# A delta head's gated output: the subtraction of its low half issued behind the next level's masked copies

**Profile.** How to read it: one execution, slowest core, us unless ns; L and a number is a source line. 1 busy time by engine, 2 the same in 40 slices (tenths; PEclk the granted TensorE clock), 3 DMA queues, 4 the chain that set the end, 5 groups by cost and what they waited for, 6 DMA issues and landing times. The chain is left out here.

```text
span 2546.0 us, 56136 instructions
## 1 busy us (share of the span) xinstructions
PE 2450.6 (96%) x23072; PEld 2336.7 (92%) x23072; DVE 1340.0 (53%) x2343; ACT 990.6 (39%) x1909; POOL 321.6 (13%) x398
## 2 busy tenths in 40 slices
PE   6999899999999999999989998999999999999998
PEld 5889889999999999989978887899999999999898
DVE  5566652677433434663555666427773343356644
ACT  4555532333234424542355455323332443254422
POOL 1322210000011101110003222100000010012000
PEclk9999999999999999999989999999999999999999
DMA  7111013111234323214221110231113333222122
GB/s 268 45 31 39 31 50 134 42 43 51 101 110 101 87 100 98 65 55 146 92 75 37 39 36 26 75 117 34 51 51 93 86 83 86 79 69 77 54 105 84
DMA packets 55734, 193.86 MB, mean 76 GB/s; under 512 B 9080, under 2 KB 9246, under 8 KB 55376
## 3 DMA queue, kind: packets, MB, share of 16 engines
q1 hardware_dynamic: 40352, 147.34, 17.3%
q0 software_dynamic: 15152, 43.24, 6.3%
HBM read 177.97 MB, written 8.39 MB: 73 GB/s over the span
## 5 line engine op out<-in xcount | busy, mean ns | idle before, releaser
L731 PE MATMUL proj<-h_hi,w_hi 128*128 128x320 f32 x3072 | 740.6, 321 | 7.4 <-DVE h_lo L2096 3.9
L731 PE MATMUL proj<-h_lo,w_hi 128*128 128x320 f32 x3072 | 705.2, 310 | 0.0
L731 PE MATMUL proj<-h_hi,w_lo 128*128 128x320 f32 x3072 | 699.4, 310 | 1.1 <-issue 1.1
L2096 DVE TENSOR_TENSOR w_lo<-raw,w_hi 128x1024 fp32r<-128x1024 f32 x232 | 288.9, 1246 | 521.0 <-ACT w_hi L1542 520.8
L731 PEld LDWEIGHTS proj<-h_hi,w_hi 128*128 128x128 f32 x3072 | 507.0, 189 | 22.4 <-issue 8.0
L731 PEld LDWEIGHTS proj<-h_lo,w_hi 128*128 128x128 f32 x3072 | 517.3, 189 | 0.0
L731 PEld LDWEIGHTS proj<-h_hi,w_lo 128*128 128x128 f32 x3072 | 514.2, 188 | 1.3 <-issue 1.3
L731 PE MATMUL mix<-area 64*64 64x64 f32 (+6 forms) x8176 | 472.2, 237 | 25.7 <-DVE area L2313 12.1
L731 PEld LDWEIGHTS mix<-area 64*64 64x64 f32 (+4 forms) x8176 | 406.5, 140 | 75.0 <-issue 33.9
L1542 ACT ACTIVATE w_hi<-raw 128x1024 fp32r<-128x1024 f32 x232 | 245.8, 1060 | 584.7 <-PE proj L731 382.1
L1542 ACT ACTIVATE area<-mix 128x256 f32<-128x256 f32 (+8 forms) x462 | 189.3, 433 | 626.9 <-PE mix L731 505.1
(11 more groups left out here) (299 smaller groups left out, 2659.0 us busy)
## 6 DMA issues: line engine op xcount, KB each, us to landing
raw<-in_w_in SPq DMA_DIRECT2D x128, 512.0 KB, 3.5
raw<-in_w_mb SPq DMA_DIRECT2D x96, 512.0 KB, 3.5
raw<-in_w_mod POOLq DMA_DIRECT2D x32, 512.0 KB, 4.7
area<-in_bias POOLq DMA_DIRECT2D x64, 128.0 KB, 4.6
raw<-in_w_out SPq DMA_DIRECT2D x16, 512.0 KB, 3.5
out_x<-area SPq DMA_DIRECT2D x10, 512.0 KB, 2.6
merged<-in_w_mod SPq DMA_DIRECT2D x8, 512.0 KB, 11.5
area<-area POOLq DMA_DIRECT2D x64, 64.0 KB, 2.0
```

What stands on the lines that cost most here:

```text
L731: return T.matmul(out, l, r, start=start, stop=stop)
L2096: return V.tensor_tensor(out, a_, b_, op)
```

**Timings so far.**

| what | value |
|---|---|
| median of 3 runs | 2548.55 us (2547.03 to 2548.59) |
| the profiled execution's own time | 2547.58 us |
| its span | 2546.0 us |
| granted TensorE clock, mean | 0.993 |
| PE busy | 2450.6 us, 96% of the span |
| DVE (VectorE) busy | 1340.0 us, 53% |
| ACT (ScalarE) busy | 990.6 us, 39% |
| POOL (GpSimd) busy | 321.6 us, 13% |

**Task.**

```python
sol = lax.linalg.triangular_solve(lower + jnp.eye(CHUNK), rhs, left_side=True, lower=True, unit_diagonal=True)
...
o_f, s_f = gdn_chunked(q, k, v, g_all[0], beta_all[0], s0[:, 0])
o_b, s_b = gdn_chunked(rev(q), rev(k), rev(v), rev(g_all[1]), rev(beta_all[1]), s0[:, 1])
o = rmsnorm(o_f + rev(o_b), norm_g)
y = merge_heads(o) * jax.nn.silu(z.astype(jnp.float32))
...
br = jnp.einsum('blkw,kwd->blkd', ys, p['w_branch'])
```

**Modification.**

`split_y` is cut in two. For the delta heads, `A_out` now makes only the rounded copy `y_hi`; the subtraction that makes `y_lo`, with the signal `A_y`, is issued behind `update(h, 2)` for the heads finished between levels (`h - 1` for h = 1, 2, 3), and at the same place as before for the last head. The other mixers' calls of `split_y` are as they were.

```diff
-            def split_y(h, sig):
+            def split_y_hi(h):
 
                 fence()
                 V.tensor_copy(y_hi[:, h, :], tmp640[:, :])
+
+            def split_y(h, sig, whole=True):
+
+                if whole:
+                    split_y_hi(h)
                 fence()
                 tt(y_lo[:, h, :], tmp640[:, :], y_hi[:, h, :].bitcast(f32), ALU.subtract).then_inc(sig.sem, sig.step)
@@ A_out(h, at)
-                    split_y(h, A_y)
+                    split_y_hi(h)
@@ for h in range(HEADS)
                     if h:
                         A_out(h - 1, psum_a[int(h == HEADS - 1)])
                     update(h, 2)
+                    if h:
+                        split_y(h - 1, A_y, False)
                     if more:
                         A_convolve(h + 1, 0)
                     update(h, 3)
@@ after the scan of the last head
                 A_out(HEADS - 1, M)
+                split_y(HEADS - 1, A_y, False)
                 argument_rest()
```

**Effect.** About level: a run takes 0.24% less time than it did.

| kernel | median | runs | lowest to highest |
|---|---|---|---|
| before | 2545.12 us | 21 | 2540.22 to 2548.59 us |
| changed | 2539.12 us | 21 | 2535.41 to 2541.16 us |

The changed kernel takes 0.9976 of the time before, 95% interval 0.997 to 0.9982: 6.0 us less between the medians. The median before is now one of 21 runs; the 2548.55 us that stood over the first table was one of three. The profiled executions have spans of 2546.0 and 2537.3 us; their time on record is 2547.58 and 2538.86 us.

A forecast was written before the change was run, and what follows sets the result against it. TensorE was taken to bound the kernel, but the chain of matmul, masked copies and next matmul the last delta head's solve. Savings of 2.23 and 2.22 us, about 4.4 us, took 2548.55 to 2544.1 us, range 2541.8 to 2547.0.

The forecast's parts named there:

- the copies start when the cast ends: Last delta head, level 2: copies put ahead of the subtraction can start at about 315.5, the second direction's at about 316.5.
- 0.36 us of idle time stays: Last delta head: TensorE still idles 0.36 us, as at levels whose copies stand directly behind their products.
- The term for this, 2.23 + 2.22 = 4.4 us: TensorE idle time saved in the last delta head: 2.23 us in layer 0, 2.22 us in layer 1, together about 4.4 us.
- heads 1 and 2 win and lose nothing: TensorE has projection columns to do meanwhile; VectorE was idle 3.19 us before level 3's copies, so nothing is won or lost.
- the copies are not stretched by the GpSimd pass: Masked copies now beside the GpSimd pass: no stretching expected, since all 80 second copies took 495 to 523 ns.
- the slower end: GpSimd pass holds the copies; subtraction paid behind them in the two last heads, 2 x 0.8 us or so, for 2550.2 us.
- The subtraction's 2.79 us was put down to the GpSimd pass beside it: Last delta head, before level 2's copies: the subtraction took 2.79 us, held by a GpSimd pass that began just before it.
- The sum is 2548.55 - 4.4 = 2544.1 us: Whole kernel: time before, 2548.55 us, less about 4.4 us for both layers' last delta heads, gives 2544.1 us.
- The prediction's range: Whole kernel: measured time expected between 2541.8 and 2547.0 us.

**Why the prediction was right in its mechanism and wrong in its sum.**

The main cause of the gain: in the last delta head, in each layer, the subtraction that makes `y_lo` no longer stands between the cast that makes `y_hi` and the masked copies, where it met a GpSimd pass. TensorE's idle time in front of the solve's next level, level 3, fell from 2.59 and 2.58 us to 0.36 us in both layers.

- The forecast that the copies start when the cast ends, and that 0.36 us of idle time stays, held in the changed kernel's trace: 0.36 us stood there in both layers. It need not hold in every execution: in two variants of the change, profiled once each, a half-clock part came ahead of the place in layer 0, the cast met the pass, and 1.24 and 1.25 us were left there. The term for this, 2.23 + 2.22 = 4.4 us, agrees with 4.8 ± 0.5 us measured at equal mean clock (TensorE's granted clock, with times set against it by a straight line through all runs). With the change in layer 0 alone it was 2.0 us, in layer 1 alone 2.0 us.
- The forecast that heads 1 and 2 win and lose nothing held as far as could be measured: with the change in these heads alone the kernel took 0.9992 of the time before, interval 0.9984 to 1.0001, and 0.3 ± 0.6 us less at equal mean clock; with the change in the last head alone it was the full 0.9975. In the kernel before the subtraction was stretched to 2.79 us in these heads too, but there TensorE had other columns to work on. The convolution behind the moved subtraction ended in time: VectorE still idled 2.62 us before the copies of level 3, against 3.19 us.
- The forecast that the copies are not stretched by the GpSimd pass held: 498 to 522 ns over all 80 of the second masked copies. So the slower end, in which they would be, did not come.
- The subtraction's 2.79 us was put down to the GpSimd pass beside it. This was shown: with that pass made to wait for the subtraction, and nothing moved, the subtraction took 0.82 us, the idle time fell to 0.63 us, and the kernel took 0.9974 of the time before. So most of the gain, 2.59 - 0.63 = 1.96 us of a layer's 2.23 us, is the meeting avoided, and only 0.27 us is the order itself.

The step that failed is the last one, "The sum is 2548.55 - 4.4 = 2544.1 us", in two of its terms. They put the measured 2539.12 us 5.0 us under the sum and outside the range.

The first is where the sum starts. 2548.55 us was the median of three runs; over 21 runs the same kernel has 2545.12 us, which is 3.4 us of the miss. The kernel before varies with its mean granted clock: of 51 further runs the 13 at 0.992 averaged 2548.3 us and the 15 at 0.995 averaged 2542.7 us. The prediction's range, 5.2 us wide, left no room for where in this spread its three runs had fallen.

The second is that the sum has no term for the clock. The gain between the medians is 6.0 us where the sum has 4.4 us, and the clock is about the size of these other 1.6 us: over the runs the mean clock rose from 0.99373 to 0.99471, and at 1.78 us per 0.001 that is 1.7 us. In the profiled execution of before, TensorE was granted 1.2 GHz for a part of the stretch right behind layer 1's idle time, worth 1.55 us by the matched matmuls; the changed kernel kept 2.4 GHz there. Over the traces of both kernels and six variants, with two such solves each, half clock stood in the stretch behind an idle time of 2.58 us or more in six solves of seven, and behind a shorter one in none of nine. That the idle time brings the half clock is what these traces suggest, but it isn't settled. In two of the six it came only about 16 us after the idle time, with other short idle times between. Three of the nine had a half-clock part a few us ahead of the place, behind an idle time of 1.31 us. And the kernel with the change in heads 1 and 2 alone kept both idle times and still had, over its 11 runs, a mean clock of 0.99445, nearer to the changed kernel's than to that of before. How much of the 1.7 us is the change's own stays open.

The Trainium skill bears on the meeting. In "SBUF — State Buffer", section "SBUF: two separate sides", it says that VectorE and GpSimd take one pair of SBUF ports in turn, each for a whole instruction, and that a VectorE operation with two SBUF inputs is among those that need it while GpSimd reads SBUF. The traces agree: the subtraction ended only 0.7 us behind the pass (2.79 us in place of 0.82 us), and beside a GpSimd memset, which reads nothing, it took its 0.82 us.

**What to carry to other kernels.**

Before an instruction is moved because it is long, ask why it is long, and whether anybody waits for it (of six stretched subtractions two cost time): one that takes over three times its usual time beside another engine's pass can be moved, or the pass can, and the gain is nearly the same. In a chain with nothing to fill it, whatever VectorE does ahead of the step that TensorE waits for should read PSUM or be kept away from GpSimd's passes; the cast that stayed ahead of the copies was still hit, for 1.20 to 1.22 us in most traces and 2.73 to 2.74 us in three, in place of 0.49 us. Start a sum from a median over enough runs to see the kernel's own spread, and look at the granted clock behind each long idle time of TensorE before pricing its removal.

**What was not expected of the hardware.**

- VectorE instructions that read SBUF alone and started beside a GpSimd pass ended only behind it, whatever their form: the subtraction 0.7 us behind (2.79 us as `tensor_tensor`, 2.78 us when it was issued as `scalar_tensor_tensor`), the cast 0.9 us behind when it began 0.5 us into the pass (2.74 us, 0.49 us alone), and masked copies with data and mask in SBUF 0.4 us behind (up to 2.37 us, 0.52 us alone). A `scalar_tensor_tensor` whose large first input lay in PSUM took 0.88 us beside a pass, and masked copies of data in PSUM 0.50 to 0.53 us.
- A half-clock part at level 1 shifts VectorE against GpSimd by about 1.3 us (120 matmuls took 5.26 us in place of 3.94 us), and with that which instruction meets the pass that had stretched the subtraction: in all three solves with such a part ahead it was the cast, in the other thirteen it was not, and there the subtraction met it unless it stood behind the copies or the pass waited for it. With the copies ahead of the subtraction, the same instructions of the last head's solve left 0.36 us of idle time in front of level 3 in one execution and 1.24 us in another.
- The mean granted clock of the same kernel varied from 0.992 to 0.997 between runs, with 8.5 us between the averages of these two ends (13 runs at 0.992 at 2548.3 us, one at 0.997 at 2539.8 us).
